# Decay rows of a state-space recurrence: spread over the partitions by TensorE and PSUM instead of by transfers from memory

**Trace summary.** How to read it: one execution, slowest core, us unless ns; L and a number is a source line. 1 busy time by engine, 2 the same in 40 slices (tenths; PEclk the granted TensorE clock), 3 DMA queues, 4 the chain that set the end, 5 groups by cost and what they waited for, 6 DMA issues and landing times.

```text
span 4061.6 us, 40587 instructions
## 1 busy us (share of the span) xinstructions
PE 3432.1 (85%) x13374; PEld 2350.4 (58%) x13374; DVE 2878.0 (71%) x5745; ACT 1625.6 (40%) x4216; POOL 1207.1 (30%) x1094
## 2 busy tenths in 40 slices
PE   7999997989989777888899777988989876777776
PEld 6877875666667564566667564666667562322222
DVE  3632128898887788899777789899788788655544
ACT  4643013566434223676434223576434222232222
POOL 1000002333333224333333223333333224433332
PEclk8999998989999988999999988999999988999999
DMA  6543447999999989999999988999999979999998
GB/s 204 174 161 128 148 138 296 387 372 394 395 420 423 423 310 352 379 398 416 397 425 420 423 309 353 375 396 417 396 423 414 423 288 360 426 426 427 427 427 355
DMA packets 252119, 1444.49 MB, mean 356 GB/s; under 512 B 31608, under 2 KB 31608, under 8 KB 118788
## 3 DMA queue, kind: packets, MB, share of 16 engines
q0 software_dynamic: 164976, 1133.94, 68.5%
q1 hardware_dynamic: 86800, 307.82, 20.5%
q10 hardware_dynamic: 132, 0.12, 0.0%
HBM read 1439.31 MB, written 7.13 MB: 356 GB/s over the span
## 4 chain that ended last, share of the span: by engine, by line
DMA 29%; DVE 27%; PE 25%; ACT 11%; issue 7%; POOL 1%; ACTq 0%; DVEq 0%; POOLq 0%
DMA rows<-in_w_uv,idx 27%; PE banks L594 14%; DVE rows L1455 7%; DVE x L1464 6%; PE sums L856 4%; ACT arena L922 4%; DVE arena L1266 3%; PE banks L856 2%; PE banks L733 1%; ACT L1048 1%; ACT L922 1%; DMA arena<-a_rows 1%; DVE arena L1292 1%; DVE arena L1363 1%; PE banks L763 1%
## 5 line engine op out<-in xcount | busy, mean ns | idle before, releaser
L561 POOL DMA_INDIRECT rows<-in_w_uv,idx x1024 | 1159.6, 1132 | 2228.6 <-DVE x L1464 1323.6
L1455 DVE CUSTOM_DVE_ANT_0 rows<-rows,xn 128x1024 f32<-128x1024 f32 x1024 | 1242.1, 1221 | 522.5 <-DMA rows<-in_w_uv,idx 520.6
L594 PE MATMUL banks<-hT,ring 128*128 128x256 f32 x6656 | 1497.5, 383 | 37.1 <-ACT arena L967 15.8
L594 PEld LDWEIGHTS banks<-hT,ring 128*128 128x128 f32 x6656 | 1268.3, 192 | 288.4 <-issue 88.4
L856 PE MATMUL sums<-rows,diag 128*128 128x512 f32 x1612 | 823.3, 649 | 282.6 <-ACT diag L1061 256.9
L856 PEld LDWEIGHTS sums<-rows,diag 128*128 128x128 f32 x1612 | 317.7, 206 | 669.7 <-ACT diag L1061 342.5
L1048 ACT ACTIVATE gelu<-hid 128x2 f32<-128x2 f32 x512 | 103.7, 203 | 1457.0 <-DVE hid L1455 1455.9
L1464 DVE SCALAR_TENSOR_TENSOR x<-rows,wgt,x 128x1024 f32<-128x1024 f32 x493 | 631.8, 1281 | 36.2 <-ACT wgt L1053 35.1
L1266 DVE SCALAR_TENSOR_TENSOR arena<-banks,pr,arena 128x254 f32<-128x254 f32 (+1 forms) x512 | 245.9, 481 | 118.2 <-ACT arena L950 104.5
L856 PE MATMUL banks<-rows,diag 128*128 128x512 f32 x512 | 238.3, 609 | 79.3 <-ACT diag L1061 79.3
L1053 ACT ACTIVATE wgt<-gelu,gate 128x1 f32<-128x1 f32 x1024 | 246.1, 287 | 16.8
(11 more groups left out here) (205 smaller groups left out, 2541.4 us busy)
## 6 DMA issues: line engine op xcount, KB each, us to landing
ring<-in_w_ssd SPq DMA_DIRECT2D x192, 512.0 KB, 7.5
ring<-in_w_att SPq DMA_DIRECT2D x144, 512.0 KB, 8.1
ring<-in_w_mrg SPq DMA_DIRECT2D x128, 512.0 KB, 13.3
arena<-a_rows POOLq DMA_DIRECT2D x32, 1024.0 KB, 11.4
ring<-in_w_qry SPq DMA_DIRECT2D x64, 512.0 KB, 5.5
arena<-bias_tiles POOLq DMA_DIRECT2D x16, 1152.0 KB, 9.2
ring<-in_w_out SPq DMA_DIRECT2D x32, 512.0 KB, 17.9
rows<-in_w_uv,idx POOLq DMA_INDIRECT x1024, 12.5
```

The costliest lines, as they stand in the source:

```text
L561: nc.gpsimd.indirect_dma_start(out=rows[n % NB][:, :], out_offset=None, in_=w_uv, in_offset=bass.IndirectOffsetOnAxis(ap=idx[:, t, s:s + 1 ...
L594: mm = pe.matmul(out, w[:, k * P:(k + 1) * P], rhs[:, k0 + k, :], start=start and k == 0, stop=stop and k == n - 1)
L1455: v.tensor_tensor_reduce(u, u, xn2[:, (n // SLOTS_T) % 3, :], 1.0, 0.0, ALU.mult, ALU.add, hid[:, k:k + 1]).then_inc(u_done, 1)
```

**Timings so far.**

| | before |
|---|---|
| median of 3 runs | 4065.91 us |
| profiled execution: its own time, its span | 4063.43 us, 4061.6 us |
| PE, DVE, ACT, POOL busy | 3432.1 us (85%), 2878.0 (71%), 1625.6 (40%), 1207.1 (30%) |
| DMA over the span | 1444.49 MB, mean 356 GB/s |
| transfers of decay rows (L522) | 32 of 1024 KB, 11.4 us to landing (median) |
| starts of two successive ones, first pass | 199.82 and 224.44 us |
| starts of two successive ones, third pass | 1822.68 and 1862.74 us |
| exponentials (L922) | 768 of 128x128, 388 ns each, 230.8 us; 53 table loads |
| masks (L1280), 1660 to 1980 us | 14 of 128x1024, 1219 ns each |

**Computes.**

```python
Acs = jnp.cumsum((dt * A).reshape(b, c, Q, G, R), axis=2)
tril = np.tril(np.ones((Q, Q), dtype=bool))[:, :, None, None]
seg = jnp.exp(jnp.where(tril, Acs[:, :, :, None] - Acs[:, :, None, :], -jnp.inf))
CB = jnp.einsum('bclgn,bcsgn->bclsg', Cc, Bc)
y_diag = jnp.einsum('bclsgr,bcsgrp->bclgrp', CB[..., None] * seg, xg)
...
y_f = ssd_chunked(xs, dt[:, :, 0], A[0], Bm, Cm)
flip = lambda t: jnp.flip(t, axis=1)
y_b = flip(ssd_chunked(flip(xs), flip(dt[:, :, 1]), A[1], flip(Bm), flip(Cm)))
y = y_f + y_b + D_skip.astype(jnp.float32)[:, None] * xs
```

**Change tried.** The copy in memory and the 32 transfers are dropped. TensorE instead multiplies a column of the identity, broadcast to 64 x 128, with the 64 rows of summed decays (`aT`), which leaves one row in all 128 partitions of PSUM bank 4. A portion is two rows (two matmuls of 256 columns); four portions a step follow each other through the same bank. For each, VectorE adds the mask from PSUM into SBUF, and ScalarE takes two unmasked exponentials from PSUM, frees the bank (`bc_far`), and then takes four masked ones from SBUF. The masking is now in the next step, interleaved with the projections, and `weigh` comes after the four convolutions. `aT` moves to a place of its own that lives through the recurrence.

```diff
--- before.py
+++ after.py
@@ -322,7 +321,9 @@
         rel_w, hot_rel, mask_rel, row_rel = first[:, 3 * RW:3 * RW + NG * 8], first[:, 0:RW], first[:, RW:2 * RW], first[:, 2 * RW:3 * RW]
 
         used[0] = 0
-        aBC = cut(2, RH, SEQ)
+        used[0] = 6 * SEQ
+        aT = cut(SEQ)
+        used[0] = 2 * RH * SEQ
         bneg = cut(2, 64)
         xtok = cut(2, 2 * P)
         decays = used[0]
@@ -343,7 +344,6 @@
         used[0] = decays
         dr0, dax, du, dw, dln, dd, dz, da, dtv, dtc, lndt = (cut(2, 64) for _ in range(11))
         aexp = cut(64)
-        aT = cut(SEQ)
 
         def conv_out(g, j):
 
@@ -422,8 +422,8 @@
             ("dt_mm", 1), ("dt_ax", 1), ("dt_u", 2), ("dt_w", 1), ("dt_ln", 1), ("dt_a", 1), ("dt_c", 1), ("dt_l", 1),
             ("dt_cs", 1), ("dt_T", 2)))
         dt_v = count("dt_v", 9)
-        aT_out, bc_in = count("aT_out", 16), count("bc_in", 16 * GROUPS)
-        masked, ex, added, m_ok = (count(n, k * GROUPS) for n, k in (("masked", 2), ("ex", 4), ("added", 1), ("m_ok", 2)))
+        bc_mm, bc_far = count("bc_mm", 4 * GROUPS), count("bc_far", 4 * GROUPS)
+        masked, ex, added, m_ok = (count(n, k * GROUPS) for n, k in (("masked", 4), ("ex", 4), ("added", 1), ("m_ok", 2)))
         c_acc, c_tap, c_ok, c_s = (count(n, k * GROUPS) for n, k in (("c_acc", 4), ("c_tap", 12), ("c_ok", 4), ("c_s", 4)))
         z_s, cb_mm, cb_ev, xt_mm, xt_ok, y_mm, y_v, y3_ok, sq_ok, y_ok, sq_sum = (count(n, k * GROUPS) for n, k in (
             ("z_s", 1), ("cb_mm", 1), ("cb_ev", 1), ("xt_mm", 1), ("xt_ok", 1), ("y_mm", 1), ("y_v", 2), ("y3_ok", 1),
@@ -517,23 +517,6 @@
 
             def mixer(m):
 
-                def decay_rows(g):
-                    src = spread(a_dram[:, g * RH:(g + 1) * RH, :].rearrange("d h t -> d (h t)"), 0, P)
-                    pool.dma_start(aBC.rearrange("p d h t -> p d (h t)"), src).then_inc(bc_in.sem, 16)
-
-                yield place("ssd", 0, 0.5)
-                pool.wait_ge(dt_T.sem, dt_T.at(m, 2))
-                if m:
-                    pool.wait_ge(bc_in.sem, bc_in.at(m, 0))
-                pool.dma_start(a_dram.rearrange("d h t -> (d h) t"), aT[0:64]).then_inc(aT_out.sem, 16)
-                yield place("ssd", 0, 0.65)
-                pool.wait_ge(aT_out.sem, aT_out.at(m, 16))
-                decay_rows(0)
-                for g in range(1, GROUPS):
-                    yield place("ssd", g, 0.4)
-                    pool.wait_ge(ex.sem, ex.at(m, 4 * g))
-                    decay_rows(g)
-
                 def bias_tiles(hp):
                     pool.dma_start(BM, bias_dram[hp]).then_inc(bm_in.sem, 16)
 
@@ -641,6 +624,20 @@
                                                start=(n == 0), stop=(n == len(parts) - 1))
                     mm.then_inc(dt_cs.sem, 1)
 
+                def decay_rows(g, c):
+
+                    if c:
+                        pe.wait_ge(bc_far.sem, bc_far.at(m, 4 * g + c))
+                    elif g:
+                        pe.wait_ge(y_v.sem, y_v.at(m, 2 * g))
+                    else:
+                        pe.wait_ge(dt_T.sem, dt_T.at(m, 2))
+                    for i in range(2):
+                        at = 32 * (c // 2) + RH * g + 2 * (c % 2) + i
+                        mm = pe.matmul(pb(4)[:, i * SEQ:(i + 1) * SEQ], ident[0:64, at:at + 1].broadcast_to([64, P]), aT[0:64],
+                                       start=True, stop=True)
+                    mm.then_inc(bc_mm.sem, 1)
+
                 def heads(g):
 
                     pe.wait_ge(m_ok.sem, m_ok.at(m, 2 * g + 2))
@@ -670,6 +667,8 @@
                         project(m, "ssd", g, j, pb(j, SEQ) if j < 4 else pb(5)[:, (j - 4) * SEQ:(j - 3) * SEQ], hT)
                         if g == 0 and j == 2:
                             decay_sums()
+                        if g and j < 4:
+                            decay_rows(g - 1, j)
                         yield place("ssd", g, 0.133 * (j + 1))
                     if g:
                         heads(g - 1)
@@ -705,7 +704,11 @@
                         else:
                             pe.wait_ge(s_v.sem, s_v.at(m, 4 * hp))
                             pe.wait_ge(r_ms.sem, r_ms.at(m, 1))
+                        if hp == 0 and u == 0:
+                            decay_rows(GROUPS - 1, 0)
                         project(m, "att", hp, u, pb(u, SEQ), hT)
+                        if hp == 0 and u < 3:
+                            decay_rows(GROUPS - 1, u + 1)
                         yield place("att", hp, 0.077 * (u + 1))
                         if hp == 0 and u == 3:
                             heads(GROUPS - 1)
@@ -912,16 +915,21 @@
                 act.wait_ge(dt_c.sem, dt_c.at(m, 1))
                 act.activation(lndt, dtc, ACT.Ln).then_inc(dt_l.sem, 1)
 
-                def exps(g, rs):
-
-                    act.wait_ge(masked.sem, masked.at(m, 2 * g + 2))
+                def exps(g, c):
+
+                    d, rs = c // 2, (2 * (c % 2), 2 * (c % 2) + 1)
+                    rows_of = pb(4).rearrange("p (r t) -> p r t", r=2)
+                    act.wait_ge(masked.sem, masked.at(m, 4 * g + c + 1))
+                    for i, r in enumerate(rs):
+                        col = 32 * d + RH * g + r
+                        k, si, src = ((2, 0, rows_of[:, i, P:]), (3, 1, rows_of[:, i, 0:P]))[d]
+                        ins = act.activation(Eb[:, r, k, :], src, ACT.Exp, bias=bneg[:, si, col:col + 1])
+                    ins.then_inc(bc_far.sem, 1)
                     for r in rs:
-                        for k, d, si, src in ((1, 0, 0, None), (2, 0, 0, aBC[:, 0, r, P:2 * P]), (5, 0, 1, None),
-                                              (3, 1, 1, aBC[:, 1, r, 0:P]), (4, 1, 1, None), (0, 1, 0, None)):
-                            col = 32 * d + RH * g + r
-                            ins = act.activation(Eb[:, r, k, :], Eb[:, r, k, :] if src is None else src, ACT.Exp,
-                                                 bias=bneg[:, si, col:col + 1])
-                        ins.then_inc(ex.sem, 1)
+                        col = 32 * d + RH * g + r
+                        for k, si in (((1, 0), (5, 1)), ((4, 1), (0, 0)))[d]:
+                            ins = act.activation(Eb[:, r, k, :], Eb[:, r, k, :], ACT.Exp, bias=bneg[:, si, col:col + 1])
+                    ins.then_inc(ex.sem, 1)
 
                 def after_heads(g):
 
@@ -936,19 +944,17 @@
                         act.activation(yT[:, 2 * g + i, :], y3[:, i, :], ACT.Copy, scale=pr[:, o:o + 1]).then_inc(y_ok.sem, 1)
 
                 for g in range(GROUPS):
-                    if g:
-                        yield place("ssd", g, 0.05)
-                        exps(g - 1, (0, 1))
                     for j in range(4):
                         o = PW_CONV + g * 32 + 8 * j
                         yield place("ssd", g, 0.133 * (j + 1) + 0.01)
-                        if g and j == 1:
-                            exps(g - 1, (2, 3))
                         act.wait_ge(unit.sem, used_up(m, "ssd", g, j))
                         if j >= 2 and g >= 2:
                             act.wait_ge(y_v.sem, y_v.at(m, 2 * g - 2))
                         act.activation(conv_out(g, j), pb(j, SEQ), ACT.Identity, bias=pr[:, o + 5:o + 6],
                                        scale=pr[:, o + 2:o + 3]).then_inc(c_acc.sem, 1)
+                        if g:
+                            yield place("ssd", g, 0.133 * (j + 1) + 0.05)
+                            exps(g - 1, j)
                     if m and g == LATE_STEPS - 1:
                         yield place("ssd", g, 0.64)
                         softmax(part_of(m - 1, SLOTS_T))
@@ -970,15 +976,15 @@
                     yield place("ssd", g, 1.02)
                     if g:
                         after_heads(g - 1)
-                yield place("att", 0, 0.05)
-                exps(GROUPS - 1, range(4))
-
                 for hp in range(4):
                     for u in range(6):
+                        if hp == 0 and u < 4:
+                            yield place("att", 0, 0.077 * u + 0.04)
+                            exps(GROUPS - 1, u)
                         yield place("att", hp, 0.077 * (u + 1) + 0.01)
                         act.wait_ge(unit.sem, used_up(m, "att", hp, u))
                         if hp == 0 and u == 0:
-                            act.wait_ge(ex.sem, ex.at(m, 4 * GROUPS))
+                            act.wait_ge(y_mm.sem, y_mm.at(m, GROUPS - 1))
                         act.activation(qk[u], pb(u, SEQ), ACT.Copy, scale=HD ** -0.5 if u % 2 == 0 else 1.0).then_inc(p_ev.sem, 1)
                         if hp == 0 and u == 3:
                             yield place("att", 0, 0.37)
@@ -1271,14 +1277,13 @@
                         else:
                             ins.then_inc(c_ok.sem, 1)
 
-                def mask(g):
-
-                    v.wait_ge(bc_in.sem, bc_in.at(m, 16 * (g + 1)))
-                    if g:
```

(28 more changed lines are left out.)

**Outcome.** Slower: a run takes 1.1% more time than it did.

After the change the kernel takes 4106.93 us, median of four runs (4101.79 to 4111.19), beside 4064.02 us of the kernel before in the same comparison. The ratio is 1.011, 95% interval 1.0098 to 1.0123: 1.1% slower, 42.9 us.

A forecast was written before the change was run, and what follows sets the result against it. TensorE bounds the first pass; TensorE, VectorE and DMA are near their limits later, transfers busy but not ending steps. 4066 + 25 (first-pass matmuls) - 10 (wait gone) + 25 (later passes) = 4106 us, 8 times in 10 between 4040 and 4170.

The forecast's parts named there:

- the first pass's term: First pass: the added matmuls lie wholly on the path, 8 x 3.1 = 25 us more.
- that of the later passes: Later 24 steps: TensorE gets 74 us more work, has some 4 us idle a step; a third stays, 25 us.
- What bounds the steps: First pass: TensorE sets the 24.6 us step; later passes: TensorE, VectorE, DMA near their limits, transfers not ending the step.
- The other side of the forecast: Later passes: DMA at 0.98 paces them, 2.4 us back each step, total 4020 us; chance of over 0.2% faster 0.24.
- The relief that the prediction counted on: Later passes: removing 32 transfers of 1 MB, about 1 of some 16 MB a step, helps keep the cost to 25 us.
- The size of the added matmuls in the first pass: First pass: eight matmuls a step of 256 columns at 385 ns each, 3.1 us a step.
- The trip through memory: First pass: TensorE's one wait of 14.6 us for the first weighted decays mostly goes, 10 us back.
- more waits for diagonals behind additional table loads: Later passes: about two more pairs of table loads a step at 1283 ns, 5 us of ScalarE, bring more diagonal waits.

**Why the total was right and two of its terms were not.**

The change took 42.9 us more. The main cause is TensorE's new time for the broadcast matmuls, and above all that they multiply 64 rows between matmuls of 128. The kernel before with only these matmuls added took 4101.1 us, 37.9 us more than before; the changed kernel with the same matmuls over 128 rows instead of 64 took 4069.3 us, 37.7 us less than the change and 6 us above before. The prediction of 4106 us met 4106.93 us. That closeness is luck: the first pass's term was 14 us too small, that of the later passes 11 us too large, and in the profiles 6 us lie where the prediction had no term.

**What bounds the steps.** The prediction held TensorE to set the steps of the first pass, and the transfers to be busy without ending the steps of the later ones. The first held: those steps grew with TensorE's new time alone, by as much in the kernel before with only the matmuls added as with the whole change. The second is shown for the changed kernel: with the 32 transfers put back beside it it took 4105.8 us, no different, although the DMA share of the third pass's steps rose from 0.93 to 0.97. For the kernel before, at 0.98, it rests on the waits, in which VectorE stood for gathered rows for 2.6 us in 320. The other side of the forecast, in which the lighter traffic gives back 2.4 us in each later step and the total falls to 4020 us, did not come. The relief that the prediction counted on among its reasons for the later passes was worth nothing that these runs can see.

**The size of the added matmuls in the first pass: the step that failed first.** The prediction took 385 ns, the mean time of one instruction, for one matmul and got 3.1 us a step and 25 us in the pass. A step grew by 5.02 us, from 24.61 to 29.63, and with the matmuls alone the first pass grew by 39.2 us (232.9 to 272.1 us). Two things were missed. A matmul in fp32 is two instructions in this trace, and those start 0.22 us apart in a stream (a projection of 16 takes 3.485 us), so the mean time of one in the profile overlaps its neighbours': sixteen of them cost 3.46 us a step, which is what the version with 128 rows shows (28.07 us). And each change from operands of 128 rows to operands of 64 and back costs about 0.2 us: 0.39 us a portion (two matmuls, of which a step has four portions), 1.56 us a step, 29.63 against 28.07 us. The Trainium skill says of this, in "TensorEngine Tiling (Array Packing)", Key Properties, that changing the tiling mode drains TensorE. The traces agree with a cost at each change, and put about 0.2 us on it: at a change the weight load starts only with its own matmuls, and at the same place with 128 rows it starts 0.2 us ahead of them, under the matmuls before. What holds it back, no run here tells.

**The trip through memory.** The prediction gave 10 us back for the wait of 14.6 us before the first weighted decays (VectorE's products that TensorE needs for the recurrence). Its net came out near: the first pass grew by 27.8 us with the change, against 39.2 us with the matmuls alone, 11.4 us less. But that is two terms. The wait went wholly, and from the first to the second product of C and B the pass took 29.5 us instead of 44.9 with the matmuls alone, 15.3 us less. Behind the last group, whose portions now come in the attention step, TensorE has a new wait of 2.6 us and then runs the recurrence in 3.22 us instead of 1.95: 3.9 us lost again, which the prediction had not looked at.

**The later passes.** The prediction let a third of the added time stay, 25 us of 74. The added time was larger, 5.02 us in each of 24 steps or about 120 us, and 14.0 us of it stayed in the profile. Its reasons failed in part. It expected more waits for diagonals behind additional table loads, four a step; fewer came (61 in the 24 later steps, 1283 ns each, none in the first pass), ScalarE had room, and the wait for diagonals in a stretch of 320 us of the third pass fell from 19.7 to 0.9 us. On the length of a load the Trainium skill, "ScalarE: Activation LUTs", What ACT_TABLE_LOAD costs, agrees with 1283 ns. It adds a drain of about 1380 ns for a switch, of which this trace shows nothing on either side of a load: an activation of 0.40 us starts at 1851.50 us, the load at 1851.91 and its first exponential at 1853.21, and the measurement decides.

What hid TensorE's work was TensorE's own idle time. With the matmuls alone, in the old order of exponentials, the later passes took 1045.9 us against 1045.0 before, and TensorE's waits in seven steps of the third pass fell from 31.6 to 7.1 us. The clock changed with them: the granted clock of the second pass's steps was 0.94 before, with its many waits, and 0.99 with the matmuls. Before the runs I had credited the finer portions with this; that theory fell. With finer portions, transfers and no broadcast matmuls the kernel took 4047.2 us, 16 us less than before, and its later passes 1030.1 us. Matmuls of 128 rows ride free on that too: 1027.5 us. Those of 64 rows don't: 1059.0 us, 31.5 us more, of the 37 us that 1.56 us in 24 steps come to. With them TensorE's time is full.

**What the later passes did lose.** VectorE's weighting of the decays was placed behind the routing's gates in the fourth step, where VectorE stands for a softmax. With the weighting ahead of the gates the kernel took 4099.3 us, 7.6 us less, and those steps went from 44.9, 49.1 and 46.9 us to 43.3 or 43.4. In the profiles the later passes fell by 10.9 us, from 1059.0 to 1048.1, of the 14.0 that they had gained. The prediction did not look at the order on VectorE. The late steps of these passes are TensorE's alone: in the last three steps of the third pass it is busy for 118.77 of 119.27 us, and those steps fall by exactly the 1.56 us that 128-row operands save. So the two causes overlap: either mended alone takes back more than half of the 14.0 us.

**What to carry to other kernels.**

Cost added matmuls by how far apart whole groups of them start in a stream, not by the mean time of one instruction, and count the instructions in the profile against the matmuls in the program. Where a stage has one full engine (the first pass here), each added microsecond of it is paid in full; where all engines are nearly full but wait for each other, find out which waits the new work can fill before pricing it, and take nothing for relief of a queue that no engine waits for. A small matmul between large ones should keep their operand height, if zeros can fill the rest.

**What the runs showed of the hardware that I had not expected.**

- Half the rows made a matmul dearer, not cheaper: two fp32 matmuls of 256 columns between projections add 1.25 us with 64 rows and 0.86 us with 128. Over the kernel that is 37.7 us. At each change of height the weight load lost its 0.2 us of overlap with the matmuls before it.
- After waits of 3.15 us (in the changed kernel) and 3.47 us (in the kernel before) TensorE went on at a granted clock of 0.50 and 0.67; 0.50 is the lower of its two levels, 1.2 GHz, and 0.67 a stretch with both. The second is at the diagonals:

```profile
1879.40 2.93 PE L856 MATMUL sums<-rows,diag 128*128 128x512 f32 x4 [3.47 <-ACT diag L1061]
```

  The window 1879.40 to 1882.12 us reads a clock of 0.67. The four instructions take 1.88 us elsewhere. Not every wait of this length does it: with 128-row broadcasts, two waits of the third pass's attention, 2.64 and 3.17 us long, were followed by clocks of 0.50 and 1.00. Work put into such a gap can be free, or nearly so: 5 us more of matmuls in each later step cost 0.9 us in three passes.
- A DMA share of 0.97 at 391 GB/s ended none of these steps: 1 MB more or less in a step of 40 us changed the time by about 1 us in the whole changed kernel, within the spread of the runs.
